# One vector add for every two PSUM banks in the down projection of a feed-forward block

## The chip, the core and the metric

The program runs on one core of one Trainium2 chip. The metric is the device time of the whole program in microseconds, the median of several runs. The profile is one further execution, recorded by the hardware profiler; its times are read as microseconds from the start of its span.

In the profile PE is TensorE's matrix multiplications, PEld the loading of their stationary operand (the profile shows the two halves of one matmul instruction on two rows), DVE is VectorE, ACT is ScalarE, POOL is GpSimd, and SPq is the queue of SyncE that starts transfers.

## What is computed

The program is one layer of a bidirectional encoder (windowed attention, a state-space scan, attention into a memory, then a feed-forward block) over 1280 tokens in all, 1024 of a prompt and 256 of a sample. The change touches the last stage, the feed-forward block:

```python
x = x + mix @ w_out
u = dwconv_centred(rms_norm(x, norm2_w) @ w_ffn_up, ffn_conv_w, ffn_conv_b)
gate, up = u[..., :D_FF], u[..., D_FF:]
return x + (jax.nn.silu(gate) * up) @ w_ffn_down
```

The model width is 1024 and D_FF is 2816. All data are 32-bit floats, and every product is made as three products of high and low parts: high by high, high by low, low by high.

## The kernel before

The function `ffn` cuts D_FF into 22 blocks of 128 channels (`NF = 22`). For block i:

- `project(i)` on TensorE multiplies the normed tokens by the gate half (g = 0) and by the up half (g = 1) of the block's weights, 72 matmuls each: for each half 1280 token columns in pieces of 512, 512 and 256, into three PSUM banks, eight blocks of the model width, three products. `proj[:, 0]` holds the three banks of the gate half, `proj[:, 1]` those of the up half.
- ACT copies each half to SBUF (`copy`), DVE runs the convolution of three taps (`conv`, three instructions a half), ACT applies SiLU, DVE multiplies gate by up and splits the result into `a_hi` and `a_lo` (`hidden`).
- `down(i)` on TensorE multiplies the 128 channels of the block by their 1024 columns of the down weights, for 10 tiles of 128 tokens (`NT = 10`). A tile has two halves of 512 columns (`PW = 512`), and each half takes three matmuls into one PSUM bank. That is 60 matmuls a block.
- `adds(i)` on DVE adds each half from PSUM to `x`, which stays in SBUF as `y` (the trace calls it x) and gathers the sum over the 22 blocks: 20 instructions of 512 columns a block.

TensorE works in the order project(0), project(1), down(0), project(2), down(1), ..., project(21), down(20), down(21). DVE works in the order conv of the gate half of block i, adds(i-1), conv of the up half of block i, hidden(i), and splits of the next weights between them. The transfers of weights are started by SyncE, far ahead.

All eight banks of PSUM are taken: six by `proj` and two by `sums`. The down projection has no banks of its own beyond `sums`: it also uses the three of `proj[:, 0]` once ACT has copied the gate half out of them. So the halves of a block go through a ring of five banks (`RING = 5`): three of `proj[:, 0]`, then two of `sums`. Two semaphores order it. TensorE raises `summed` with the third matmul of each half, and DVE waits for it before it adds that half. DVE raises `added` with each add, and TensorE waits for the add five halves back (L2404) before it writes the bank again. `project(i)` waits too (L2383), since it writes `proj[:, 0]`: for all adds of down(i-2) but the last two, whose halves lie in `sums`. At the end of the program SyncE stores each tile of `x` when both of its halves of the last block are added (L2225).

Of the kernel before, what the change touches and what calls it, by code (L numbers as in the profile page):

```python
# [15 lines left out]
ALU = mybir.AluOpType  # L16
# [3 lines left out]
P = 128  # L20
# [4 lines left out]
NT = TP + TS  # L25
# [7 lines left out]
NF = F // P  # L33
EPS = 1e-6
PW = 512
# [2121 lines left out]
def ffn(nc, hi, lo, w_up, w_down, conv_w, conv_b, y, out):  # L2157
# [5 lines left out]
    with ExitStack() as ctx:  # L2163
# [26 lines left out]
        summed, added = b.sem("ff_summed"), b.sem("ff_added")  # L2190
        stored = b.sem("ff_stored")
        block = b.block()
        G = 2 * NT
        RING = 5

        def ring(g):

            k = g % RING
            return proj[:, 0, k * PW:(k + 1) * PW] if k < 3 else sums[:, k - 3]  # L2200

        w_up_v = w_up.rearrange("(k p) (g n) -> p k g n", p=P, g=2)

        @block.sync
        def _(sp):
            def load(i, first=False):

                if not first:
                    sp.wait_ge(u_split, i + 1)
                for g in range(2):  # L2210
                    sp.dma_start(raw_u[:, :, g], w_up_v[:, :, g, ds(i * P, P)]
                                 ).then_inc(first_loaded[g] if first else u_loaded, 16)
                if not first:
                    sp.wait_ge(d_split, i)
                sp.dma_start(raw_d[:, :], w_down[ds(i * P, P), :]).then_inc(d_loaded, 16)

            load(0, True)
            sp.dma_start(taps[:, :, :], conv_w).then_inc(const_loaded, 16)
            sp.wait_ge(const_loaded, 16)
            sp.dma_start(bias[:, :], conv_b).then_inc(const_loaded, 16)  # L2220
            with sp.Fori(1, NF) as i:
                load(i)

            with sp.Fori(0, NT) as t:
                sp.wait_ge(added, (NF - 1) * G + 2 * t + 2)  # L2225
                sp.dma_start(out[ds(t * P, P), :], y[:, ds(t, 1), :]).then_inc(stored, 16)
            sp.wait_ge(stored, 16 * NT)

# [65 lines left out]
        @block.vector  # L2294
        def _(dve):
            nc.vector.memset(padded[:, :], 0.0).then_inc(zeroed, 1)

            def first_up_weights(g):
                dve.wait_ge(u_hi_done, g + 1)
                nc.vector.tensor_tensor(u_lo[:, 0, :, g], raw_u[:, :, g], u_hi[:, 0, :, g].bitcast(FP32),  # L2300
                                        ALU.subtract).then_inc(u_split, 1)

            def up_weights(i, s):
                dve.wait_ge(u_hi_done, i + 2)
                nc.vector.tensor_tensor(u_lo[:, s], raw_u[:, :, :, :], u_hi[:, s].bitcast(FP32),
                                        ALU.subtract).then_inc(u_split, 1)

            def down_weights(i, s):
                dve.wait_ge(d_hi_done, i + 1)
                nc.vector.tensor_tensor(d_lo[:, s], raw_d[:, :], d_hi[:, s].bitcast(FP32),  # L2310
                                        ALU.subtract).then_inc(d_split, 1)

            def conv(i, g, dst):
                n = 3 * (2 * i + g)
                c = i + g * NF
                mid = slice(1, GAP + 1 + DEC)
                dve.wait_ge(copied, 2 * i + g + 1)
                if g == 0 and not (isinstance(i, int) and i == 0):

                    dve.wait_ge(a_lo_done, i)  # L2320
                nc.vector.tensor_scalar(dst[:, mid], padded[:, mid], taps[:, ds(c, 1), 1],  # L2321
                                        bias[:, ds(c, 1)], ALU.mult, ALU.add).then_inc(conved, 1)
                dve.wait_ge(conved, n + 1)
                nc.vector.scalar_tensor_tensor(dst[:, mid], padded[:, 0:GAP + DEC], taps[:, ds(c, 1), 0],  # L2324
                                               dst[:, mid], ALU.mult, ALU.add).then_inc(conved, 1)
                dve.wait_ge(conved, n + 2)
                nc.vector.scalar_tensor_tensor(dst[:, mid], padded[:, 2:GAP + 2 + DEC],  # L2327
                                               taps[:, ds(c, 1), 2], dst[:, mid],
                                               ALU.mult, ALU.add).then_inc(conved, 1)

            def hidden(i):
                mid = slice(1, GAP + 1 + DEC)
                dve.wait_ge(gated, i + 1)
                dve.wait_ge(conved, 6 * i + 6)  # L2334
                nc.vector.tensor_tensor(gate[:, mid], gate[:, mid], up[:, mid], ALU.mult).then_inc(acted, 1)  # L2335
                dve.wait_ge(a_hi_done, i + 1)
                nc.vector.tensor_tensor(a_lo[:, mid], gate[:, mid], a_hi[:, mid].bitcast(FP32),  # L2337
                                        ALU.subtract).then_inc(a_lo_done, 1)

            def adds(i):  # L2340
                for t in range(NT):
                    for c in range(2):
                        g = 2 * t + c
                        dve.wait_ge(summed, G * i + g + 1)
                        v = y[:, t, c * PW:(c + 1) * PW]
                        nc.vector.tensor_tensor(v, v, ring(g), ALU.add).then_inc(added, 1)  # L2346

            for g in range(2):
                first_up_weights(g)
            dve.wait_ge(const_loaded, 32)  # L2350
            down_weights(0, 0)
            up_weights(1, 1)
            conv(0, 0, gate)
            conv(0, 1, up)
            hidden(0)
            down_weights(1, 1)
            with dve.Fori(0, (NF - 2) // 2) as j:
                for s in range(2):
                    i = 2 * j + s + 1
                    up_weights(i + 1, s)  # L2360
                    conv(i, 0, gate)
                    adds(i - 1)
                    conv(i, 1, up)
                    hidden(i)
                    down_weights(i + 1, s)
            conv(NF - 1, 0, gate)
            adds(NF - 2)
            conv(NF - 1, 1, up)
            hidden(NF - 1)
            adds(NF - 1)  # L2370

        @block.tensor
        def _(pe):
            X, U = (hi, lo), (u_hi, u_lo)

            def project(i, s, first=False):
                for g in range(2):
                    pe.wait_ge(u_split, g + 1 if first else i + 2)
                    if not first:
                        pe.wait_ge(copied, 2 * i - 1 + g)  # L2380
                    if g == 0 and not (isinstance(i, int) and i < 2):

                        pe.wait_ge(added, G * (i - 1) - 2)  # L2383
                    for t0, n in ((0, PW), (PW, PW), (2 * PW, TOK - 2 * PW)):
                        for k in range(KC):
                            for r, (w, x) in enumerate(((0, 0), (0, 1), (1, 0))):
                                m = nc.tensor.matmul(proj[:, g, t0:t0 + n], U[w][:, s, k, g],  # L2387
                                                     X[x][:, k, t0:t0 + n],
                                                     start=(k == 0 and r == 0), stop=(k == KC - 1 and r == 2))
                    m.then_inc(projected, 1)  # L2390

            def down(i, s, first=False, last=False):
                pe.wait_ge(a_lo_done, i + 1)
                pe.wait_ge(d_split, i + 1)
                if not last:

                    pe.wait_ge(copied, 2 * i + 3)
                for t in range(NT):
                    c0 = 1 + t * P + (t >= TP)
                    for c in range(2):  # L2400
                        g = 2 * t + c
                        if not (first and g < RING):

                            pe.wait_ge(added, G * i + g + 1 - RING)  # L2404
                        cols = slice(c * PW, (c + 1) * PW)
                        for r, (a, w) in enumerate(((a_hi, d_hi), (a_hi, d_lo), (a_lo, d_hi))):
                            m = nc.tensor.matmul(ring(g), a[:, c0:c0 + P], w[:, s, cols],  # L2407
                                                 start=(r == 0), stop=(r == 2))
                        m.then_inc(summed, 1)

            project(0, 0, True)
            project(1, 1)
            down(0, 0, True)
            with pe.Fori(1, NF // 2) as j:
                for s in range(2):
                    i = 2 * j + s
                    project(i, s)
                    down(i - 1, 1 - s)
            down(NF - 1, 1, last=True)

# [92 lines left out]
```

## Time and profile before

| What | Value |
|---|---|
| device time, median of 3 runs | 2162.61 us (2162.03 to 2163.28) |
| the profiled execution | span 2164.3 us; no other time of it is given |
| TensorE (PE) busy | 2037.8 us, 94% of the span |
| VectorE (DVE) busy | 1366.9 us, 63% |
| ScalarE (ACT) busy | 607.4 us, 28% |
| feed-forward block | from 1224.17 us, its first transfer, to the end of the span |
| adds of the down projection (L2346) | 440 instructions of 128x512, 181.4 and 120.9 us in all |
| matmuls of the down projection (L2407) | 1320, most of them at 0.39 us of recorded duration |
| mean granted TensorE clock | 0.958 of full speed |

### The profile page before, as it was taken

The page shows a single profiled execution, that of the slowest core. Times are in us where ns is not written, and L with a number is a line of the kernel's source. Part 1 is how long each engine was busy: PE and PEld are TensorE (multiplying, and loading weights), DVE is VectorE, ACT ScalarE, POOL GpSimd, SP SyncE. Part 2 cuts the span into 40 slices and gives each one's busy share as a digit, 9 for nine tenths or more (in the row PEclk, how much of TensorE's full clock was granted, in tenths as well). Part 3 has the DMA queues.
Part 4 walks back from the last instruction along what each step waited for, and adds up shares of the span by engine and source line. Part 5 has one row for each costly group of instructions (what it writes and reads, how often), then busy time and mean ns, then how long its engine had stood idle before and what let it go on. Part 6 is the DMA issues. An engine that isn't in the chain of part 4 may idle for free. (4 is left out here: it accounts for less than half of the span.)

```text
span 2164.3 us, 29762 instructions
## 1 busy us (share of the span) xinstructions
PE 2037.8 (94%) x10642; PEld 1739.0 (80%) x10642; DVE 1366.9 (63%) x1936; ACT 607.4 (28%) x1172; POOL 226.6 (10%) x242
## 2 busy tenths in 40 slices
PE   4999999998787999898999799999999999999997
PEld 3887888887777999777888588888888888888885
DVE  6664687555765888682325457667657757766766
ACT  5111122112765666540013221211211211211120
POOL 2000485510331101000000000000000000000000
PEclk7999999999777999899999899999999999999998
DMA  5323233224552112245211211201111111021102
GB/s 176 107 88 113 87 103 110 97 91 146 168 175 85 48 51 80 81 141 191 68 37 42 69 48 30 58 29 29 56 32 29 38 49 29 29 58 29 29 10 97
DMA packets 111042, 164.12 MB, mean 76 GB/s; under 512 B 8656, under 2 KB 68080, under 8 KB 109680
## 3 DMA queue, kind: packets, MB, share of 16 engines
q1 hardware_dynamic: 81712, 119.64, 17.6%
q10 hardware_dynamic: 29248, 43.41, 5.7%
q8 instruction: 49, 0.80, 0.1%
q14 instruction: 33, 0.27, 0.0%
HBM read 125.45 MB, written 37.57 MB: 75 GB/s over the span
## 5 line engine op out<-in xcount | busy, mean ns | idle before, releaser
L2387 PE MATMUL ff_proj<-h_hi,ff_uhi 128*128 128x512 f32 (+1 forms) x1056 | 374.9, 355 | 10.4 <-DVE ff_ulo L2300 10.4
L2387 PE MATMUL ff_proj<-h_lo,ff_uhi 128*128 128x512 f32 (+1 forms) x1056 | 374.7, 355 | 0.0
L2387 PE MATMUL ff_proj<-h_hi,ff_ulo 128*128 128x512 f32 (+1 forms) x1056 | 374.4, 355 | 0.0
L2346 DVE TENSOR_TENSOR x<-x,ff_proj 128x512 f32<-128x512 f32 x264 | 181.4, 687 | 185.4 <-PE ff_proj L2407 183.0
L2387 PEld LDWEIGHTS ff_proj<-h_hi,ff_uhi 128*128 128x128 f32 x1056 | 200.3, 190 | 39.7 <-DVE ff_ulo L2300 10.8
L2387 PEld LDWEIGHTS ff_proj<-h_lo,ff_uhi 128*128 128x128 f32 x1056 | 200.3, 190 | 28.6
L2387 PEld LDWEIGHTS ff_proj<-h_hi,ff_ulo 128*128 128x128 f32 x1056 | 200.1, 189 | 28.0
L656 PE MATMUL pj_bank<-pj_whi,act_hi 128*128 128x512 f32 x400 | 159.6, 399 | 0.0
L656 PE MATMUL pj_bank<-pj_whi,act_lo 128*128 128x512 f32 x400 | 156.0, 390 | 0.0
L656 PE MATMUL pj_bank<-pj_wlo,act_hi 128*128 128x512 f32 x400 | 155.7, 389 | 0.0
L2258 ACT ACTIVATE ff_padded<-ff_proj 128x1024 f32<-128x1024 f32 x44 | 45.2, 1028 | 350.7 <-PE ff_proj L2387 350.7
L2270 ACT ACTIVATE ff_ahi<-ff_gate 128x1281 fp32r<-128x1281 f32 x22 | 28.1, 1278 | 380.8 <-DVE ff_gate L2335 380.8
L2346 DVE TENSOR_TENSOR x<-x,ff_sums 128x512 f32<-128x512 f32 x176 | 120.9, 687 | 2.7 <-PE ff_sums L2407 0.9
L1225 PEld LDWEIGHTS at_ops<-at_v,at_pt 128*128 128x128 f32 x832 | 112.6, 193 | 2.5 <-DVE at_pt L1143 2.0
L2407 PE MATMUL ff_proj<-ff_dhi,ff_ahi 128*128 128x512 f32 x264 | 104.9, 397 | 9.2 <-DVE ff_alo L2337 9.2
L1225 PE MATMUL at_ops<-at_v,at_pt 128*128 128x64 f32 (+1 forms) x832 | 111.6, 267 | 1.1 <-DVE at_pt L1143 1.0
L1090 ACT ACTIVATE at_pr<-at_sm,at_nm 128x385 f32<-128x385 f32 (+1 forms) x160 | 91.9, 575 | 73.0 <-DVE at_nm L1160 57.2
L1160 DVE CUSTOM_DVE_ANT_0 at_sm<-at_sps,at_mask,at_nsink 128x384 f32<-128x384 f32 (+1 forms) x160 | 90.0, 563 | 30.1 <-PE at_sps L1241 14.3
L2407 PE MATMUL ff_proj<-ff_dhi,ff_alo 128*128 128x512 f32 x264 | 104.9, 397 | 0.0
L2407 PE MATMUL ff_proj<-ff_dlo,ff_ahi 128*128 128x512 f32 x264 | 104.7, 396 | 0.0
L2060 DVE TENSOR_TENSOR x<-x,wo_bank 128x1024 f32<-128x1024 f32 (+1 forms) x20 | 24.4, 1221 | 125.1 <-PE wo_bank L2128 125.1
L656 PEld LDWEIGHTS pj_bank<-pj_whi,act_lo 128*128 128x128 f32 x400 | 75.1, 188 | 15.9
(269 smaller groups left out, 4206.1 us busy)
## 6 DMA issues: line engine op xcount, KB each, us to landing
ff_rawu<-w_up SPq DMA_DIRECT2D x44, 512.0 KB, 4.9
pj_raw<-w_in SPq DMA_DIRECT2D x28, 512.0 KB, 3.7
ff_rawd<-w_down SPq DMA_DIRECT2D x22, 512.0 KB, 3.6
sf_rows<-scratch_acs_rows SPq DMA_DIRECT2D x10, 1024.0 KB, 7.8
wo_raw<-w_out SPq DMA_DIRECT2D x16, 512.0 KB, 3.7
scratch_proj<-hd_pieces ACTq DMA_DIRECT2D x30, 256.0 KB, 2.0
n_x<-tokens SPq DMA_DIRECT2D x14, 512.0 KB, 4.3
hd_pieces<-scratch_xbc_tiles SPq DMA_DIRECT2D x10, 512.0 KB, 4.5
```

The lines of the kernel that those rows point to most:

```text
L656: m = nc.tensor.matmul(out, left(a, k), right(c, k), start=(k == 0 and i == 0), stop=(k == KC - 1 and i == 2))
L1090: nc.scalar.activation(pr[:, h % 4, 0:w], sm[:, h, 0:w], ACT.Exp, bias=nm[:, s, h:h + 1], scale=-1.0, accum_out=rowsum[:, s, h:h + 1]).the ...
L1160: v.tensor_tensor_reduce(out=sm[:, h, 1:1 + w], in0=s_ps[:, h % 2, 0:w], in1=mask[:, k0 * P:k0 * P + w], scale=-(DH ** -0.5), scalar=nsink ...
L1225: m = T.matmul(o_ps[:, h], pt[:, h % 2, k - k0], rhs, start=(k == k0), stop=(k == k1 - 1))
L2060: v.tensor_tensor(x, x, bank[:, s], ALU.add).then_inc(added, 1)
L2258: nc.scalar.activation(padded[:, 1:1 + SEQ], proj[:, g, 0:SEQ], ACT.Copy)
L2270: nc.scalar.activation(a_hi[:, 1:GAP + 1 + DEC], gate[:, 1:GAP + 1 + DEC], ACT.Copy).then_inc(a_hi_done, 1)
L2346: nc.vector.tensor_tensor(v, v, ring(g), ALU.add).then_inc(added, 1)
L2387: m = nc.tensor.matmul(proj[:, g, t0:t0 + n], U[w][:, s, k, g], X[x][:, k, t0:t0 + n], start=(k == 0 and r == 0), stop=(k == KC - 1 and r ...
L2407: m = nc.tensor.matmul(ring(g), a[:, c0:c0 + P], w[:, s, cols], start=(r == 0), stop=(r == 2))
```

## The change

The ring of five banks becomes two pairs of banks that take turns: the first two banks of `proj[:, 0]`, and the two of `sums`. A tile of 128 tokens fills one pair with its six matmuls, and DVE adds the whole tile, 1024 columns, with one instruction. Both semaphores now count tiles, not halves. TensorE waits for the add two tiles back, once before the six matmuls of a tile. The third bank of `proj[:, 0]` isn't used by the down projection any more. `project(i)` waits for all adds of down(i-2) but the last.

```diff
-        G = 2 * NT
-        RING = 5
+        G = NT
+        PAIRS = 2
 
         def ring(g):
-            k = g % RING
-            return proj[:, 0, k * PW:(k + 1) * PW] if k < 3 else sums[:, k - 3]
+            return proj[:, 0, 0:2 * PW] if g % PAIRS == 0 else sums[:, :, :].rearrange("p a n -> p (a n)")
...
             with sp.Fori(0, NT) as t:
-                sp.wait_ge(added, (NF - 1) * G + 2 * t + 2)
+                sp.wait_ge(added, (NF - 1) * G + t + 1)
...
             def adds(i):
                 for t in range(NT):
-                    for c in range(2):
-                        g = 2 * t + c
-                        dve.wait_ge(summed, G * i + g + 1)
-                        v = y[:, t, c * PW:(c + 1) * PW]
-                        nc.vector.tensor_tensor(v, v, ring(g), ALU.add).then_inc(added, 1)
+                    dve.wait_ge(summed, G * i + t + 1)
+                    v = y[:, t, :]
+                    nc.vector.tensor_tensor(v, v, ring(t), ALU.add).then_inc(added, 1)
...
-                        pe.wait_ge(added, G * (i - 1) - 2)
+                        pe.wait_ge(added, G * (i - 1) - 1)
...
                 for t in range(NT):
                     c0 = 1 + t * P + (t >= TP)
+                    if not (first and t < PAIRS):
+                        pe.wait_ge(added, G * i + t + 1 - PAIRS)
                     for c in range(2):
-                        g = 2 * t + c
-                        if not (first and g < RING):
-                            pe.wait_ge(added, G * i + g + 1 - RING)
                         cols = slice(c * PW, (c + 1) * PW)
                         for r, (a, w) in enumerate(((a_hi, d_hi), (a_hi, d_lo), (a_lo, d_hi))):
-                            m = nc.tensor.matmul(ring(g), a[:, c0:c0 + P], w[:, s, cols],
+                            m = nc.tensor.matmul(ring(t)[:, cols], a[:, c0:c0 + P], w[:, s, cols],
                                                  start=(r == 0), stop=(r == 2))
-                        m.then_inc(summed, 1)
+                    m.then_inc(summed, 1)
```

How the change moves instructions is seen in the built programs. On TensorE a pass of the down projection inside the loop begins like this before. A matmul row stands for the load of the stationary operand and the multiplication together; `sf_early` is the name under which the built program lists the semaphore `added` (its number was that of an earlier stage's), and `hd_mse` stands for the semaphore on the copies of the next block:

```order
L2404 REGISTER_ALU [waits hd_mse]
L2407 MATMUL ff_proj<-ff_dhi,ff_ahi 128x512 [waits sf_early]
L2407 MATMUL ff_proj<-ff_dlo,ff_ahi 128x512
L2407 MATMUL ff_proj<-ff_dhi,ff_alo 128x512
L2404 REGISTER_ALU
L2407 MATMUL ff_proj<-ff_dhi,ff_ahi 128x512 [waits sf_early]
L2407 MATMUL ff_proj<-ff_dlo,ff_ahi 128x512
L2407 MATMUL ff_proj<-ff_dhi,ff_alo 128x512
```

The same place now:

```order
L2403 MATMUL ff_proj<-ff_dhi,ff_ahi 128x512 [waits sf_early,hd_mse]
L2403 MATMUL ff_proj<-ff_dlo,ff_ahi 128x512
L2403 MATMUL ff_proj<-ff_dhi,ff_alo 128x512
L2403 MATMUL ff_proj<-ff_dhi,ff_ahi 128x512
L2403 MATMUL ff_proj<-ff_dlo,ff_ahi 128x512
L2403 MATMUL ff_proj<-ff_dhi,ff_alo 128x512
L2403 MATMUL ff_sums<-ff_dhi,ff_ahi 128x512 [waits sf_early]
L2403 MATMUL ff_sums<-ff_dlo,ff_ahi 128x512
```

The matmuls are the same 60 in the same order; the wait stands on the first matmul of every six in place of every three, and each wait is for the adds of two tiles back.

On DVE, inside the loop, the adds of a pass follow the last instruction of the gate half's convolution, before:

```order
L2327 SCALAR_TENSOR_TENSOR ff_gate<-ff_padded,ff_taps,ff_gate 128x1281
L2344 ISA
L2346 TENSOR_TENSOR x<-x,ff_proj 128x512
L2344 REGISTER_ALU
L2346 TENSOR_TENSOR x<-x,ff_proj 128x512
L2344 REGISTER_ALU
L2346 TENSOR_TENSOR x<-x,ff_proj 128x512
L2344 REGISTER_ALU
L2346 TENSOR_TENSOR x<-x,ff_sums 128x512
```

and now:

```order
L2326 SCALAR_TENSOR_TENSOR ff_gate<-ff_padded,ff_taps,ff_gate 128x1281
L2341 ISA
L2343 TENSOR_TENSOR x<-x,ff_proj 128x1024
L2341 REGISTER_ALU
L2343 TENSOR_TENSOR x<-x,ff_sums 128x1024
L2341 REGISTER_ALU
L2343 TENSOR_TENSOR x<-x,ff_proj 128x1024
```

A pass has 10 adds of 1024 columns where it had 20 of 512; nothing else on DVE changes its place.

## Rows read from the trace of the kernel before

**Rows 1.** Busy time by stretch; columns are named in the first line.

```profile
core 0: us, PE busy (x) PEld busy (x) DVE busy (x) ACT busy (x) POOL busy (x), PEclk, DMA share, GB/s
1290.00:1600.00 310.00, 310.00 (x1515) 261.14 (x1514) 215.95 (x234) 56.14 (x59) 0.00 (x0) 1.00 0.12 36
...
1600.00:2118.00 518.00, 518.00 (x2560) 437.92 (x2559) 344.89 (x365) 96.74 (x100) 0.00 (x0) 1.00 0.12 34
...
2142.00:2164.30 22.30, 16.61 (x60) 12.89 (x59) 13.74 (x20) 0.00 (x0) 0.00 (x0) 0.81 0.59 236
```

**Rows 2.** Waits from 1228 us on: total us, times, longest us.

```profile
DVE x L2346 <- PE ff_proj L2407: 183.0, 24, 9.0
...
PE ff_proj L2407 <- DVE ff_alo L2337: 9.2, 1, 9.2
```

**Rows 3.** Chain that ended last: two up projections following each other; start, us, what.

```profile
1593.10 27.54 PE ff_proj L2387 x144
...
1634.58 27.54 PE ff_proj L2387 x144
```

**Rows 4.** Timeline of down(20): start us, us, engine, line, what.

```profile
2118.31 0.40 PE L2407 MATMUL ff_proj<-ff_dhi,ff_ahi 128*128 128x512 f32 x1
...
2118.77 0.40 PE L2407 MATMUL ff_proj<-ff_dhi,ff_alo 128*128 128x512 f32 x1
...
2119.21 2.08 DVE L2346 TENSOR_TENSOR x<-x,ff_proj 128x512 f32<-128x512 f32 x3 [9.02 <-PE ff_proj L2407]
...
2122.26 0.39 PE L2407 MATMUL ff_proj<-ff_dhi,ff_alo 128*128 128x512 f32 x1
...
2122.69 2.08 DVE L2346 TENSOR_TENSOR x<-x,ff_proj 128x512 f32<-128x512 f32 x3
...
2132.03 0.40 PE L2407 MATMUL ff_sums<-ff_dhi,ff_alo 128*128 128x512 f32 x1
```

**Rows 5.** Adds from PSUM to x by tile: shortest, median, longest ns.

```profile
L2346 DVE TENSOR_TENSOR x<-x,ff_proj x264: 686/687/690, 1289.5 to 2157.2; 128x512 f32<-128x512 f32 x132
...
L2060 DVE TENSOR_TENSOR x<-x,wo_bank x20: 1220/1222/1223, 1001.8 to 1213.0; 128x1024 f32<-128x1024 f32 x10, 128x1024 f32 x10
```

**Rows 6.** Timeline of the input projection, where matmuls wait for DVE.

```profile
58.38 1.22 DVE L442 TENSOR_TENSOR pj_wlo<-pj_raw,pj_whi 128x1024 fp32r<-128x1024 f32 x1
...
59.66 0.19 PEld L656 LDWEIGHTS pj_bank<-act_hi,pj_whi 128*128 128x128 f32 x1 [0.81 <-DVE pj_wlo L442]
...
59.99 0.39 PE L656 MATMUL pj_bank<-act_lo,pj_whi 128*128 128x512 f32 x1
...
60.80 1.23 DVE L442 TENSOR_TENSOR pj_wlo<-pj_raw,pj_whi 128x1024 fp32r<-128x1024 f32 x1
...
62.07 0.19 PEld L656 LDWEIGHTS pj_bank<-act_hi,pj_whi 128*128 128x128 f32 x1 [1.20 <-DVE pj_wlo L442]
...
62.41 0.40 PE L656 MATMUL pj_bank<-act_lo,pj_whi 128*128 128x512 f32 x1
```

**Rows 7.** Busy time by stretch around those waits; columns as in rows 1.

```profile
58.00:62.00 4.00, 2.95 (x10) 1.71 (x9) 3.47 (x5) 0.00 (x0) 0.00 (x0) 0.91 0.88 204
62.00:66.00 4.00, 3.92 (x17) 3.29 (x18) 2.51 (x6) 0.60 (x1) 0.14 (x2) 1.00 0.75 232
```

**Rows 8.** Timeline of the end: the last block's down projection and its adds.

```profile
2131.76 1.39 DVE L2346 TENSOR_TENSOR x<-x,ff_sums 128x512 f32<-128x512 f32 x2
...
2141.66 0.29 PEld L2407 LDWEIGHTS ff_proj<-ff_dhi,ff_ahi 128*128 128x128 f32 x1 [9.68 <-DVE ff_alo L2337]
...
2142.26 0.63 PE L2407 MATMUL ff_proj<-ff_dlo,ff_ahi 128*128 128x512 f32 x1
...
2142.69 0.63 PE L2407 MATMUL ff_proj<-ff_dhi,ff_alo 128*128 128x512 f32 x1
...
2147.77 0.39 PE L2407 MATMUL ff_sums<-ff_dhi,ff_alo 128*128 128x512 f32 x1
...
2157.94 1.39 DVE L2346 TENSOR_TENSOR x<-x,ff_sums 128x512 f32<-128x512 f32 x2
```

## The prediction

> **What bounds the kernel now.** I read the busy time by stretch first. From 1290 to 2118 us TensorE has work in every microsecond, 310.00 of 310.00 and 518.00 of 518.00, at a granted clock of 1.00, while VectorE is busy for 215.95 and 344.89 us, two thirds of the time [rows 1]. The view of waits says the same from the other side: in the whole feed-forward block VectorE waits 183.0 us for TensorE before the adds, and TensorE waits for VectorE once after the start, 9.2 us before the last down projection [rows 2]. So in this block the time is the sum of TensorE's matmuls, and a pass is regular: one up projection takes 27.54 us, and the next begins 1634.58 - 1593.10 = 41.48 us after it [rows 3], which leaves 13.94 us for 60 matmuls of a down projection. The timeline agrees: from the first start, 2118.31, to the last, 2132.03, there are 59 distances of 0.2325 us [rows 4]. A tile of six matmuls takes 1.395 us.
>
> What the reader is to look for next is how long a PSUM bank is tied up after its last matmul, because that is what the change lengthens. Four durations make up that path.
>
> - From the start of a half's last matmul to the start of its add: 2119.21 - 2118.77 = 0.44, 2122.69 - 2122.26 = 0.43 [rows 4]. I take 0.435.
> - The add: 0.687 for 512 columns. An add of the same kind, x plus 1024 columns of PSUM, stands in the output projection: 1.222, between 1.220 and 1.223 in 20 instances [rows 5].
> - From the end of a VectorE instruction to the load of the stationary operand that waited for it, at full clock: 58.38 + 1.22 = 59.60 to 59.66, and 60.80 + 1.23 = 62.03 to 62.07 [rows 6], 0.06 and 0.04. I take 0.05.
> - From that load to the start of the second matmul: 59.99 - 59.66 = 0.33 and 62.41 - 62.07 = 0.34 [rows 6], 0.335. Of this 0.2325 is the pace of matmuls; the other 0.10 is a load that nothing covers, since it begins only when the wait is over. I count to the second matmul because the recorded start of the first one is that of its load.
>
> **What the change removes.** Half of the adds and of the semaphore steps. VectorE saves 220 x (2 x 0.687 - 1.222) = 33 us in the block. It waits 183 us for TensorE there [rows 2], so this is worth nothing by itself: the adds only wait longer. The 60 matmuls, their order and the 13.94 us stay. Half of TensorE's waits go as well; they were met before TensorE came to them, and the 59 distances show no step at one, so I count nothing. SyncE's loads, ACT's copies and the splits hang on the same events as before and run far ahead; the third bank of `proj[:, 0]` is merely idle.
>
> **What it adds: a wait in the middle of TensorE's queue.** Before, a bank had to be free again five halves later. The path from a half's third matmul to the second matmul five halves on is 0.435 + 0.687 + 0.05 + 0.335 = 1.51 us, against 14 distances of 0.2325 = 3.26: never late. Now a pair must be free two tiles later. From the sixth matmul of a tile to the second matmul of the tile after next lie 8 distances, 8 x 0.2325 = 1.860 us. The path takes 0.435 + 1.222 + 0.05 + 0.335 = 2.042. TensorE stands still for the difference, **0.182 us**. Behind the waiting matmul everything of TensorE is queued, and TensorE sets the time, so each such stop counts in full.
>
> How many stops? Tiles 0 and 1 of a pass find both pairs free. Tile 2 is late by 0.182. Tile 3 starts 1.395 after tile 2; its own pair was filled 1.395 after that of tile 2, and so is free 1.395 later: a tie, no further stop. In tile 4 the path from tile 2 begins anew, and so on: stops at tiles 2, 4, 6 and 8. A small slip at an odd tile doesn't add up, since the even tiles are bound by their own path. The next up projection writes `proj[:, 0]` and must wait for the add of tile 8, like an eleventh tile: a fifth stop. Then:
>
> - down(0) to down(19): each is followed by an up projection, 20 x 5 = 100 stops;
> - down(20): no up projection behind it, 4 stops;
> - down(21): its first matmuls run at the lower of the two clock levels, 1.2 GHz, 2142.69 - 2142.26 = 0.43 apart, up to 2147.77 [rows 8]; six take 2.56 us there and the pair is free in time. Tiles 4, 6 and 8 run at the full clock: 3 stops.
>
> 107 x 0.182 = 19.5 us.
>
> **The two ends.** After down(20) VectorE must finish the last add before the chain of convolution and split that TensorE waits for at 2141.66, and at the end the last add stands before the last store [rows 8]. Before, what followed the last matmul was one add of 0.687; now it is one of 1.222. 2 x 0.535 = 1.1 us.
>
> **The sum.** 19.5 + 1.1 = 20.6 us more. The span of the profiled execution, 2164.3, is 1.7 us above the median of the runs, so I expect a span of about 2184.9 and, from the median of 2162.61, a time of **2183 us**. A pass should become 41.48 + 5 x 0.182 = 42.4 us.
>
> **The bounds.** The two short durations are read from two rows each, with steps of 0.01; if all are off together by 0.03 us a stop, that is 107 x 0.03 = 3.2 us: 2180 to 2187 for the forecast's own mechanism. The add of 1024 columns into these very banks isn't in the trace; the nearest rows are the output projection's 1.222, and two adds of 512, 1.374, above. At 1.374 a stop is 0.334: 35.7 + 2 x 0.687 = 37.1 us, 2200. I take 1.222, since it is the same operation on the same kind of data. The exposed load is bounded by nothing below (see the first rival). A slightly quicker VectorE row or pace of matmuls would shorten the path a little, hence 2177 as the lower end of the likeliest case.
>
> **Rivals.**
>
> *The load is hidden.* If the load of a tile's first stationary operand went ahead of the wait, the first matmul would start 0.05 after the add: 0.435 + 1.222 + 0.05 - 7 x 0.2325 = 0.080 a stop, 8.6 + 1.1 = 9.7 us, **2172 us**. Rows 6 speak against it: there the load itself starts 0.04 to 0.06 after VectorE's end, and the idle time of 0.81 and 1.20 us is the load's own; and in the built program wait, load and multiplication are one instruction. For it: where no wait stands between, loads do run beside the matmul before. The Trainium skill, "TensorE: Matmul & The Clock Gate" (table at its head), says that TensorE's queue can pull a weight load ahead of matmuls in flight. By that rule this rival's 2172 would be the time; rows 6 show that a load with a wait on it did not go ahead.
>
> *Not slower: the pair is free in time.* This needs an add of at most 1.222 - 0.182 = 1.04 us, or a semaphore that VectorE raises 0.18 us before its recorded end. Then TensorE never stops, only the two ends are left, and the time is 2163.7 us, no change; with a slightly better pace of matmuls, since VectorE reads PSUM for less time, it could even be a little faster. Against it: the add of 1024 columns has a shortest of 1.220 in 20 instances [rows 5], and no load in rows 6 starts before VectorE's end.
>
> *A stop at every tile.* If the odd tiles stopped as well, because the tie goes the wrong way in full each time: tiles 2 to 9 and the up projection, 9 a pass, 20 x 9 + 8 + 6 = 194 stops, 35.3 + 1.1 = 36.4 us, **2199 us**. Against it is the argument that tile 3's path and tile 2's are shifted by exactly one tile.
>
> *The clock falls.* If the stops brought TensorE to 1.2 GHz in the down projection, 60 matmuls would take 60 x 0.43 = 25.8 instead of 13.94 us, in 21 passes 249 us: some 2411 us. Against it: in the input projection two idle stretches of the load, 0.81 and 1.20 us, lie within 2.5 us, and the clock is granted at 1.00 in the 4 us after [rows 7]. A stop here is 0.18 us in every 2.97.
>
> **How the numbers follow.** The forecast has 0.82, the hidden load 0.08, the pair free in time 0.04, a stop at every tile (or an add of 1.374) 0.04, the clock 0.02. The likeliest case alone spans 2177 to 2189. The range reaches down to the hidden load and a little above the likeliest case: 2171 to 2192; outside it are the last three rivals, 0.10, and a few per cent of the first case's tails. A measurement of this kernel can tell about 0.2% from no change, 4.3 us. Only the pair that is free in time lies within that, 0.03, with 0.01 for a gain beyond it; all other cases are slower, 0.96.
>
> **What would show it.** In the profile of the changed kernel: the distance between two up projections 42.4 us instead of 41.48; within a down projection the starts 0.2325 apart, with one longer distance of about 0.41 between the first and second matmul of tiles 2, 4, 6 and 8 or just ahead of them; VectorE named as what ended the idle time of the load of these tiles, about 0.35 us each in the load's row, and little or none in the matmul's row, since recorded matmuls overlap; adds of 1.22 us; the clock still 1.00 in the block. The forecast is wrong if the pass stays at 41.5 us (then the pair is free in time), if it is about 41.9 (hidden load), or near 43.1 (a stop at every tile).

## The result and the profile after

The changed kernel takes 2186.26 us (median of 4 runs, 2179.3 to 2187.92), the kernel before 2162.32 us beside it. The ratio is 1.0107, with an interval of 1.0085 to 1.0129: about 23 us slower (the two medians are 23.9 us apart). Forecast were 2183 us and 20.6 us more.

The page of the changed kernel, its engines and its adds (busy us, mean ns, idle us before them):

```profile
PE 2057.8 (94%) x10642; PEld 1724.4 (79%) x10642; DVE 1334.4 (61%) x1716; ACT 607.1 (28%) x1172; POOL 225.0 (10%) x242
...
L2343 DVE TENSOR_TENSOR x<-x,ff_proj 128x1024 f32<-128x1024 f32 x110 | 134.3, 1221 | 229.7 <-PE ff_proj L2403 229.7
```

VectorE has 220 instructions fewer and is busy for 1334.4 instead of 1366.9 us, the 33 us that were worked out. It gains nothing by them: it waits longer for TensorE. The add takes 1.221 us.

Busy time by stretch (columns as in [rows 1]):

```profile
1290.00:1600.00 310.00, 310.00 (x1482) 249.67 (x1481) 196.97 (x149) 55.98 (x58) 0.00 (x0) 1.00 0.12 36
1600.00:2118.00 518.00, 518.00 (x2486) 419.11 (x2486) 327.07 (x246) 94.25 (x97) 0.00 (x0) 1.00 0.12 34
```

The clock is 1.00 as before. By busy time TensorE still seems to have no gap. But it does 2486 matmuls in the second stretch where it did 2560 [rows 1]: recorded matmuls overlap and cover the stops. The view of waits has them (total us, times, longest us):

```profile
DVE x L2343 <- PE ff_proj L2403: 229.7, 110, 9.7
...
PEld ff_proj L2403 <- DVE x L2343: 30.5, 87, 0.4
...
PEld ff_sums L2403 <- DVE x L2343: 14.2, 83, 0.2
...
PEld ff_proj L2384 <- DVE x L2343: 6.9, 20, 0.4
```

Before, the load of a stationary operand waited for no add at all [rows 2]. Now it does so 87 + 83 = 170 times in the down projection, which is nearly every tile from the third of a pass on (8 tiles in each of 22 passes), and before each of 20 up projections. Which of these waits cost time is read from the chain that ended last (start us, us, what; six matmuls are a tile):

```profile
1600.70 27.73 PE ff_proj L2384 x144
1628.43 1.40 PE ff_proj L2403 x6
1629.84 1.39 PE ff_sums L2403 x6
1631.22 1.58 PE ff_proj L2403 x6
1632.81 1.39 PE ff_sums L2403 x6
1634.19 1.60 PE ff_proj L2403 x6
1635.79 1.40 PE ff_sums L2403 x6
1637.19 1.57 PE ff_proj L2403 x6
1638.76 1.42 PE ff_sums L2403 x6
1640.18 1.57 PE ff_proj L2403 x6
1641.74 1.41 PE ff_sums L2403 x6
1643.15 27.73 PE ff_proj L2384 x144
```

A pass takes 1643.15 - 1600.70 = 42.45 us instead of 41.48 [rows 3]. Tiles 0 and 1 and the odd tiles take 1.39 to 1.42 us, tiles 2, 4, 6 and 8 take 1.57 to 1.60, and the up projection 27.73 instead of 27.54: a stop at every other tile and one before the up projection. The timeline shows the path of tile 0's banks and the tie of tile 3:

```profile
1629.44 0.40 PE L2403 MATMUL ff_proj<-ff_dhi,ff_alo 128*128 128x512 f32 x1
...
1629.87 1.22 DVE L2343 TENSOR_TENSOR x<-x,ff_proj 128x1024 f32<-128x1024 f32 x1 [9.26 <-PE ff_proj L2403]
...
1631.15 0.19 PEld L2403 LDWEIGHTS ff_proj<-ff_dhi,ff_ahi 128*128 128x128 f32 x1 [0.35 <-DVE x L2343]
...
1631.48 0.39 PE L2403 MATMUL ff_proj<-ff_dlo,ff_ahi 128*128 128x512 f32 x1
...
1632.41 0.40 PE L2403 MATMUL ff_proj<-ff_dhi,ff_alo 128*128 128x512 f32 x1
...
1632.54 0.19 PEld L2403 LDWEIGHTS ff_sums<-ff_dhi,ff_ahi 128*128 128x128 f32 x1 [0.17 <-DVE x L2343]
...
1632.64 0.39 PE L2403 MATMUL ff_sums<-ff_dhi,ff_ahi 128*128 128x512 f32 x1
```

From tile 0's sixth matmul to the add it is 0.43 us, the add takes 1.22, then it is 0.06 to the load of tile 2 and 0.33 from there to tile 2's second matmul: 1631.48 - 1629.44 = 2.04 us for what took 1.86. At tile 3 the load also waits, 0.17 us, but its matmul starts 1632.64 - 1632.41 = 0.23 after the one before, at the usual pace: a wait that costs nothing.

### The profile page after: what moved, and what is told of

Its sections match the earlier page's. It is cut to its first block and busy times, and to the rows that moved or that the text cites. A ratio compares the mean times of both kernels' runs of the same rounds, so it can differ in the third digit from the quotient of the medians.

```text
span 2186.1 us, 29162 instructions
## 1 busy us (share of the span) xinstructions
PE 2057.8 (94%) x10642; PEld 1724.4 (79%) x10642; DVE 1334.4 (61%) x1716; ACT 607.1 (28%) x1172; POOL 225.0 (10%) x242
## 5 line engine op out<-in xcount | busy, mean ns | idle before, releaser
L2343 DVE TENSOR_TENSOR x<-x,ff_proj 128x1024 f32<-128x1024 f32 x110 | 134.3, 1221 | 229.7 <-PE ff_proj L2403 229.7
L2343 DVE TENSOR_TENSOR x<-x,ff_sums 128x1024 f32<-128x1024 f32 x110 | 134.3, 1221 | 20.7 <-PE ff_sums L2403 20.7
L2403 PE MATMUL ff_proj<-ff_dhi,ff_ahi 128*128 128x512 f32 x220 | 96.8, 440 | 9.8 <-DVE ff_alo L2336 9.8
L2403 PE MATMUL ff_sums<-ff_dhi,ff_ahi 128*128 128x512 f32 x220 | 87.9, 400 | 0.0
L2403 PE MATMUL ff_proj<-ff_dhi,ff_alo 128*128 128x512 f32 x220 | 87.6, 398 | 0.0
```

What stands on the lines that cost most here:

```text
L2343: nc.vector.tensor_tensor(v, v, ring(t), ALU.add).then_inc(added, 1)
L2403: m = nc.tensor.matmul(ring(t)[:, cols], a[:, c0:c0 + P], w[:, s, cols], start=(r == 0), stop=(r == 2))
```

## The experiments

The theory is the forecast's: TensorE stops because the path from a pair's last matmul over its add to the next matmul into it, 2.04 us, is longer than the 1.86 us in which the other pair is filled. The rivals: the ring has lost a bank; one wait for each tile is too coarse; the wide add slows the matmuls beside it; a wait that isn't met has a fixed cost.

The part of the program ahead of the feed-forward block is the same in all kernels here, but takes some microseconds more or less from run to run (last section). So beside the medians stands the block alone, in the one profiled execution of each: the end of the span less the start of the first load of ff_proj.

| Kernel | median us | ratio to before (interval) | block us | a pass us |
|---|---|---|---|---|
| before | 2162.3 to 2162.8 | 1 | 2164.3 - 1230.7 = 933.6 | 41.48 |
| changed | 2186.26 | 1.0107 (1.0085 to 1.0129) | 2186.1 - 1230.7 = 955.4 | 42.45 |
| e1, four single banks | 2161.75 | 0.9988 (0.9975 to 1.0001) | 2160.2 - 1226.7 = 933.5 | 41.49 |
| e2, three pairs | 2163.40 | 0.9996 (0.9984 to 1.0009) | 2169.0 - 1234.6 = 934.4 | 41.49 |
| e3, two adds behind one wait | 2192.28 | 1.0138 (1.0118 to 1.0158) | 2187.5 - 1224.7 = 962.8 | 42.80 |
| e4, two pairs, half adds | 2161.63 | 0.9993 (0.9979 to 1.0008) | 2159.4 - 1227.2 = 932.2 | 41.49 |
| e5, adds of 936 of the 1024 columns | 2172.84 | 1.0056 (1.0036 to 1.0077) | 2166.7 - 1221.7 = 945.0 | 41.97 |
| e6, pairs swapped | 2212.82 | 1.0238 (1.0219 to 1.0258) | 2209.2 - 1226.3 = 982.9 | 43.89 |

**e1: is it the bank?** The kernel before, with four banks in its ring:

```diff
-        RING = 5
+        RING = 4
-            return proj[:, 0, k * PW:(k + 1) * PW] if k < 3 else sums[:, k - 3]
+            return proj[:, 0, k * PW:(k + 1) * PW] if k < 2 else sums[:, k - 2]
```

Expected: 

> The kernel before with its ring cut from five banks to four (the first two of proj[:, 0] and the two of sums), everything else as before: halves of 512 columns, one wait and one add for each half. Theory (the path from the last matmul into a bank to the next matmul into it is too long): the path is 0.435 + 0.687 + 0.05 + 0.335 = 1.51 us, against 11 distances of 0.2325 = 2.56 us, so no stop: as before, 2162 us, pass 41.5 us. Rival (the fifth bank is what is missed): slower, by up to the 23 us of the change.

Measured: 0.9988, and a pass of 41.49 us in the chain:

```profile
1589.02 27.54 PE ff_proj L2387 x144
...
1630.51 27.54 PE ff_proj L2387 x144
```

The fifth bank wasn't needed. The first rival falls.

**e2: is it the wide add?** The changed kernel with a third pair, the two banks of the up half, which ACT has copied out shortly after the down projection begins:

```diff
-        PAIRS = 2
+        PAIRS = 3
-            return proj[:, 0, 0:2 * PW] if g % PAIRS == 0 else sums[:, :, :].rearrange("p a n -> p (a n)")
+            return sums[:, :, :].rearrange("p a n -> p (a n)") if g % PAIRS == 0 else proj[:, g % PAIRS - 1, 0:2 * PW]
...
-                    if g == 0 and not (isinstance(i, int) and i < 2):
-                        pe.wait_ge(added, G * (i - 1) - 1)
+                    if not (isinstance(i, int) and i < 2):
+                        pe.wait_ge(added, G * (i - 1) - 2 + g)
...
+                    if t == 2 and not last:
+                        pe.wait_ge(copied, 2 * i + 4)
```

Expected: 

> The changed kernel with a third pair of banks: the two banks of the up half, once ACT has copied them, take tiles 2, 5 and 8; sums takes 0, 3, 6, 9 and proj[:, 0] takes 1, 4, 7. Adds stay at 1024 columns. Theory: the path of 2.04 us stands against 14 distances of 0.2325 = 3.26 us, so no stop is left; only the two longer last adds remain, 1.1 us: 2163.4 us, pass 41.5 us. Rival (the add of 1024 columns itself slows the matmuls beside it, or its wait costs by being there): as the changed kernel, 2183 to 2186 us, pass 42.4 us.

Measured: 0.9996. The adds still have 1024 columns and 1.221 us, and the stops are gone:

```profile
1596.95 27.54 PE ff_proj L2384 x144
1624.49 1.40 PE ff_sums L2405 x6
1625.89 2.78 PE ff_proj L2405 x12
...
1638.44 27.54 PE ff_proj L2384 x144
```

A pass is 41.49 us; two tiles in a row take 2.78. The wide add beside matmuls costs TensorE nothing. The block is 0.8 us longer than before; the two longer last adds were put at 1.1. No more than that can be said of them, since blocks with no stop at all differ by over 1 us (e1 and e4).

**e3: the add made longer.** Two adds of 512 columns behind one wait, with one signal:

```diff
-                    v = y[:, t, :]
-                    nc.vector.tensor_tensor(v, v, ring(t), ALU.add).then_inc(added, 1)
+                    for c in range(2):
+                        cols = slice(c * PW, (c + 1) * PW)
+                        v = y[:, t, cols]
+                        m = nc.vector.tensor_tensor(v, v, ring(t)[:, cols], ALU.add)
+                    m.then_inc(added, 1)
```

Expected: 

> The changed kernel with two adds of 512 columns for a tile, both behind the same wait for the whole tile, and the semaphore raised by the second. Theory: the add's part of the path grows from 1.222 to between 1.29 (if the second begins a little before the first has ended) and 1.374 us, so a stop is 0.25 to 0.34 us: 27 to 36 us for 107 stops, and 1.2 to 1.4 at the ends: 2190 to 2199 us. Rival (the wide add is what slows TensorE): without it as before or between, 2162 to 2179 us.

Measured: 1.0138, 2192.28 us. Without any wide add the kernel is slower than with it. The chain, and then the two adds in VectorE's timeline:

```profile
1597.48 27.81 PE ff_proj L2387 x144
...
1628.09 1.66 PE ff_proj L2406 x6
...
1640.28 27.79 PE ff_proj L2387 x144
```

```profile
1632.83 1.29 DVE L2345 TENSOR_TENSOR x<-x,ff_proj 128x512 f32<-128x512 f32 x2 [0.37 <-PE ff_proj L2406]
```

The two take 1.29 us together, 0.07 more than the wide one, and a pass of 42.80 us has stops of (42.80 - 41.48) / 5 = 0.26 where the changed kernel has 0.19: 0.07 more.

**e4: is it one wait for each tile?** Two pairs and one wait of TensorE for each tile, but a signal and an add for each half:

```diff
-        RING = 5
+        PAIRS = 2
-            k = g % RING
-            return proj[:, 0, k * PW:(k + 1) * PW] if k < 3 else sums[:, k - 3]
+            k = g % 4
+            return proj[:, 0, k * PW:(k + 1) * PW] if k < 2 else sums[:, k - 2]
...
+                    if not (first and t < PAIRS):
+                        pe.wait_ge(added, G * i + 2 * (t + 1 - PAIRS))
                     for c in range(2):
                         g = 2 * t + c
-                        if not (first and g < RING):
-                            pe.wait_ge(added, G * i + g + 1 - RING)
```

(against the kernel before)

Expected: 

> Two pairs of banks and one wait of TensorE for each tile, as in the changed kernel, but TensorE signals each half and DVE adds each half of 512 columns when it is there. Theory: only the second half's add lies on the path, 0.435 + 0.687 + 0.05 + 0.335 = 1.51 us against 8 distances of 0.2325 = 1.86 us: no stop, as before, 2162 us. Rival (two pairs with one wait a tile are too coarse for TensorE): as the changed kernel, 2183 to 2186 us.

Measured: 0.9993. One up projection follows the other after 41.49 us:

```profile
1589.69 27.54 PE ff_proj L2387 x144
...
1631.18 27.54 PE ff_proj L2387 x144
```

With the same pairs and the same wait the stop is gone as soon as the first half is added while the second is being filled. So neither the pairs nor their waits are the cause, but the length of the add that begins after the last matmul.

**e5: the add made shorter.**

```diff
-                    v = y[:, t, :]
-                    nc.vector.tensor_tensor(v, v, ring(t), ALU.add).then_inc(added, 1)
+                    v = y[:, t, 0:936]
+                    nc.vector.tensor_tensor(v, v, ring(t)[:, 0:936], ALU.add).then_inc(added, 1)
```

Expected: 

> The changed kernel with adds of 936 instead of 1024 columns; the last 88 columns of each tile's down projection are left out of the sum. Theory: the add is 88 columns, 0.09 us, shorter, and a stop is the path less a fixed 1.86 us, so each stop falls from 0.19 to 0.10 us: 107 x 0.10 + 0.9 = 11.6 us, 2174 us, pass 42.0 us. Rival (a stop has a fixed cost, or the cost goes with the width of the add): 2184 us or as the changed kernel, pass 42.4 us.

Measured: 1.0056, some 12 us; the medians are 10 us apart, the blocks 945.0 - 933.6 = 11.4. The last 88 columns of each tile are missing from the sum. The add and a pass:

```profile
L2343 DVE TENSOR_TENSOR x<-x,ff_proj 128x936 f32<-128x936 f32 x110 | 124.2, 1129 | 229.2 <-PE ff_proj L2403 229.2
```

```profile
1629.92 27.63 PE ff_proj L2384 x144
...
1671.89 27.67 PE ff_proj L2384 x144
```

The add is 1.129 us, 0.092 shorter. The pass is 1671.89 - 1629.92 = 41.97 us, so a stop is (41.97 - 41.48) / 5 = 0.10 us. Over three lengths of the add, 1.129, 1.221 and 1.29 us, a stop is 0.10, 0.19 and 0.26: microsecond for microsecond. Carried on to a stop of nothing, the add would be some 1.03 us and its path 0.43 + 1.03 + 0.06 + 0.33 = 1.85, the 1.86 of the other pair's filling: nothing fixed is left over.

**e6: the whole path laid open.** The pairs swapped, so that the last tile of a pass lies in the banks that the up projection wants next:

```diff
-            return proj[:, 0, 0:2 * PW] if g % PAIRS == 0 else sums[:, :, :].rearrange("p a n -> p (a n)")
+            return proj[:, 0, 0:2 * PW] if g % PAIRS == 1 else sums[:, :, :].rearrange("p a n -> p (a n)")
-                        pe.wait_ge(added, G * (i - 1) - 1)
+                        pe.wait_ge(added, G * (i - 1))
```

Expected: 

> The changed kernel with its two pairs swapped: even tiles go to sums, odd tiles to proj[:, 0], so the up projection behind a pass must wait for the add of the last tile, not of the last but one. Theory: the whole path shows. From the last tile's sixth matmul to the up projection's second matmul pass 2.04 instead of 2 x 0.2325 = 0.465 us, a stop of 1.58 us, beside four of 0.19 in the pass: 20 x 2.34 = 46.8 us, and 2.6 us in the last two passes: 2212 us, pass 43.8 us. Rival (what costs is having a wait that isn't met, five a pass as in the changed kernel): 2186 us.

Measured: 1.0238, 2212.82 us, a pass of 1650.21 - 1606.32 = 43.89 us:

```profile
1606.32 27.83 PE ff_proj L2384 x144
...
1650.21 27.87 PE ff_proj L2384 x144
```

```profile
1648.50 0.40 PE L2403 MATMUL ff_proj<-ff_dhi,ff_alo 128*128 128x512 f32 x1
...
1648.93 1.22 DVE L2343 TENSOR_TENSOR x<-x,ff_proj 128x1024 f32<-128x1024 f32 x1 [0.17 <-PE ff_proj L2403]
...
1650.21 0.19 PEld L2384 LDWEIGHTS ff_proj<-h_hi,ff_uhi 128*128 128x128 f32 x1 [1.75 <-DVE x L2343]
...
1650.55 0.40 PE L2384 MATMUL ff_proj<-h_lo,ff_uhi 128*128 128x512 f32 x1
```

From the last tile's sixth matmul to the up projection's second, 1650.55 - 1648.50 = 2.05 us pass: the path again, this time with no tile of the other pair to fill it. A pass has five stops as in the changed kernel, and this one is eight times as long, 2.05 - 2 x 0.2325 = 1.58 us, so a wait that isn't met has no fixed cost.

No version here beats the kernel before: e1, e2 and e4 are level with it. Its view of waits has no wait of TensorE for an add [rows 2], so there is no stop that a better ring could close.

## Why the prediction was right

- *TensorE sets the time and VectorE's gain is worth nothing.* Right: 33 us less work on VectorE, and in e2, where the stops are gone, no gain.
- *The path.* Forecast 0.435 + 1.222 + 0.05 + 0.335 = 2.042 us; measured 0.43 + 1.22 + 0.06 + 0.33 = 2.04, and 2.05 in e6. Each term came from a row of another stage or of the old adds, and each held. Of the two rows behind the 0.435 only the first is a reading of a wait: the add at 2122.69 shows no idle time before it [rows 4], so it may have followed the adds before it. The 0.43 measured now stands behind idle time.
- *The number of stops.* Five in a pass, at tiles 2, 4, 6, 8 and the up projection, with a tie at the odd tiles: the chain shows just these. The loads that waited for a pair in `proj[:, 0]`, 87 for the even tiles and 20 for the up projection, are 107, the number that was forecast. A pass was to become 42.4 us and is 42.45, so a stop is (42.45 - 41.48) / 5 = 0.19 instead of 0.182. The missing hundredth lies mostly in the odd tiles, which take 1.39 to 1.42 us, 0.04 more in this pass than four times 1.395; the even tiles are 0.185 longer on average. The reading of the rows has steps of 0.01.
- *The sum.* In the profiled executions, whose parts ahead of the block are equal (the first load starts at 1230.7 in both), the block is 955.4 - 933.6 = 21.8 us longer, where 20.6 was forecast. The loads of the up projection, before and after, divide it (first and last start behind the durations):

```profile
L2387 PEld LDWEIGHTS ff_proj<-h_hi,ff_uhi x1056: 187/188/330, 1230.7 to 2117.8; 128*128 128x128 f32 x176
```

```profile
L2384 PEld LDWEIGHTS ff_proj<-h_hi,ff_uhi x1056: 186/188/330, 1230.7 to 2137.2; 128*128 128x128 f32 x176
```

The last one, behind 20 passes, starts 2137.2 - 2117.8 = 19.4 us later, 0.97 a pass, where 100 x 0.182 = 18.2 was forecast. The other 2.4 us fall to the last two passes and the ends, for which 7 x 0.182 + 1.1 = 2.4 was forecast. The total of the runs, about 23 us, also holds what varies ahead of the block.

- *The hidden load.* It fell: the load of tile 2 starts 0.06 us after VectorE's end, and that of e6 waited 1.75 us. The Trainium skill's rule that TensorE's queue pulls a weight load ahead of matmuls in flight ("TensorE: Matmul & The Clock Gate", table at its head) does not reach a load that a semaphore holds back, by these rows.
- *The pair that is free in time, a stop at every tile, the falling clock.* The first two fell by the chain, the last by the granted clock of 1.00 in both stretches. One reading on the clock was off: the two idle stretches of 0.81 and 1.20 us don't lie within 2.5 us, but reach from 59.66 - 0.81 to 62.07, over 3.2 us [rows 6]. Nothing in the sum hangs on it.

What one run could not have told apart, the cause among bank, wait and add, rests on e1 (one bank fewer, no stop), e2 (the wide add kept, no stop) and e4 (pairs and waits kept, no stop), and on the slope of e3, the changed kernel and e5.

## What to carry to other kernels

With two buffers in turn, compare the time in which the other one is filled with the whole path of one: end of its last write, start of its reader, reader, signal, first write again. Fewer and wider instructions on an engine with slack lengthen that path, since a wide reader starts only after the last write, where two narrow ones hide the first behind the second's filling. And busy time of TensorE doesn't show such short stops (only those of 1.58 us in e6 leave a gap there: 502.25 of 518.00 us busy from 1600 to 2118 us). Look for waits of the weight load, and price them by the distance of matmul starts, since a wait of 0.17 us can cost nothing and one of 0.35 costs 0.19.

## What the runs showed of the hardware

Two adds of 512 columns behind one wait took 1.29 us together in e3, though each is recorded with 0.684 us (mean of 440): the second begins some 0.08 us before the first has ended. With a wait before each, three took 2.08 us in the kernel before [rows 4], a little more than 3 x 0.687. Whether it is the wait that keeps them apart isn't shown, since those adds came at the pace of TensorE.

The part of the program that is the same in all kernels varied. The first load of the feed-forward block started at 1221.7 us in e5 and at 1234.6 us in e2 (last columns: first and last start):

```profile
L2384 PEld LDWEIGHTS ff_proj<-h_hi,ff_uhi x1056: 186/188/334, 1221.7 to 2118.8; 128*128 128x128 f32 x176
```

```profile
L2384 PEld LDWEIGHTS ff_proj<-h_hi,ff_uhi x1056: 187/188/330, 1234.6 to 2121.7; 128*128 128x128 f32 x176
```

Two stretches ahead of it (columns as in [rows 1]), in e5 and then in e2, show the granted clock of TensorE at 0.78 against 0.73 and at 0.97 against 0.85, means over its two levels:

```profile
600.00:700.00 100.00, 78.13 (x493) 70.69 (x491) 67.63 (x137) 63.29 (x161) 28.88 (x24) 0.78 0.41 140
...
900.00:1000.00 100.00, 81.86 (x492) 69.29 (x493) 62.26 (x106) 33.87 (x104) 0.13 (x2) 0.97 0.51 183
```

```profile
600.00:700.00 100.00, 76.91 (x440) 69.70 (x439) 62.18 (x119) 58.76 (x148) 27.58 (x24) 0.73 0.41 140
...
900.00:1000.00 100.00, 80.14 (x453) 68.22 (x454) 57.50 (x102) 35.30 (x107) 0.13 (x2) 0.85 0.42 153
```

From 900 to 1200 us all eight profiles fall in line: with a granted clock of 0.98 or 0.99 (e1, e3, e5, e6) the block starts at 1221.7 to 1226.7 us, with 0.95 or 0.96 (the others) at 1227.2 to 1234.6. That the clock makes the difference is likely by these rows but was not tried. It is why a change in one stage of this kernel is better read from that stage of the profile than from the whole.
